# Differential attention on 8 cores: direct keys for half of the heads, absorbed queries for the other half

**Trace summary.** One profiled execution on the slowest core, in us unless ns is written; L12 is line 12 of the kernel. 1 busy time (PEld: TensorE's weight loads), 2 busy tenths in 40 slices (PEclk: granted clock), 3 DMA queues, 4 the chain that ended last, 5 costly groups with the idle time before them and its releaser, 6 DMA issues.

```text
span 726.8 us, 8727 instructions; the slowest of 8 cores (719.8 to 726.8 us)
## 1 busy us (share of the span) xinstructions
PE 617.2 (85%) x3320; PEld 536.4 (74%) x3320; DVE 526.0 (72%) x589; ACT 313.6 (43%) x393; POOL 167.3 (23%) x96
## 2 busy tenths in 40 slices
PE   4454555547999999999999999998899999997994
PEld 2333343336898999899998889986799999996783
DVE  0787778876666666666665789858889877787976
ACT  4422222234443334333332322464666555547762
POOL 0000000000121222111113997423133223243002
PEclk9977666767999999999999999999999999999997
DMA  7999999999544333444332323442799888847692
GB/s 185 345 339 314 344 345 343 343 317 333 181 151 145 145 121 130 141 146 145 130 118 74 106 77 110 161 157 82 267 312 306 303 276 268 291 160 282 196 349 92
DMA packets 34459, 156.79 MB, mean 216 GB/s; under 512 B 3953, under 2 KB 4209, under 8 KB 21873
## 3 DMA queue, kind: packets, MB, share of 16 engines
q1 hardware_dynamic: 34418, 156.23, 64.3%
HBM read 155.16 MB, written 1.05 MB: 215 GB/s over the span
## 4 chain that ended last, share of the span: by engine, by line
PE 67%; DMA 16%; DVE 10%; ACT 3%; issue 2%; POOL 1%; ACTq 0%; POOLq 0%; DVEq 0%
PE psA L1081 26%; DMA ada<-ada_T 16%; PE psA L1133 13%; PE psB L1066 7%; PE psB L1230 6%; PE psB L1109 6%; PE psA L1250 5%; DVE ada L809 3%; PE psA L1143 1%; DVE wv_lo L721 1%; PE psA L1174 1%; DVE hT_lo L734 1%; DVE wq_lo L721 1%; DVE z L937 1%; DVE tT_lo L721 1%
## 5 line engine op out<-in xcount | busy, mean ns | idle before, releaser
L1081 PE MATMUL psA<-hT_hi,q_tilde_hi 128*128 128x512 f32 (+5 forms) x384 | 113.6, 350 | 4.5 <-DVE q_tilde_lo L721 1.6
L1081 PE MATMUL psA<-hT_hi,q_tilde_lo 128*128 128x512 f32 (+5 forms) x384 | 110.2, 341 | 0.0
L969 POOL TENSOR_TENSOR x_square_sum<-x_square_sum,x_squares 128x1024 f32<-128x1024 f32 x15 | 35.8, 2386 | 323.1 <-ACT x_squares L482 323.1
L1081 PE MATMUL psA<-hT_lo,q_tilde_hi 128*128 128x512 f32 (+5 forms) x384 | 110.1, 341 | 0.0
L762 DVE TENSOR_TENSOR scores<-psA,scores 128x1024 f32<-128x1024 f32 (+3 forms) x96 | 71.4, 751 | 46.3 <-PE psA L1081 46.3
L809 DVE SCALAR_TENSOR_TENSOR ada<-ada,c_row 128x2048 f32<-128x2048 f32 x32 | 73.2, 2287 | 23.4 <-DMA ada<-ada_T 23.4
L1158 PE MATMUL psA<-wq_hi,hq_hi 128*128 128x512 f32 x60 | 30.0, 649 | 69.5 <-DVE hq_lo L721 69.5
L476 ACT ACTIVATE q_tilde_hi<-psB 128x512 fp32r<-128x512 f32 x64 | 38.2, 598 | 107.3 <-PE psB L1066 107.3
L1081 PEld LDWEIGHTS psA<-hT_hi,q_tilde_hi 128*128 128x128 f32 x384 | 68.0, 189 | 13.9 <-issue 4.4
L1158 PEld LDWEIGHTS psA<-wq_hi,hq_hi 128*128 128x128 f32 x60 | 16.8, 309 | 79.8 <-issue 77.0
L1081 PEld LDWEIGHTS psA<-hT_lo,q_tilde_hi 128*128 128x128 f32 x384 | 70.4, 188 | 6.5 <-issue 0.2
(11 more groups left out here) (147 smaller groups left out, 1247.1 us busy)
## 6 DMA issues: line engine op xcount, KB each, us to landing
ada<-ada_T SPq DMA_DIRECT2D x32, 1024.0 KB, 15.9
wv_raw<-w_vo SPq DMA_DIRECT2D x32, 1024.0 KB, 6.4
wk<-w_k SPq DMA_DIRECT2D x32, 512.0 KB, 5.0
wg_raw<-w_g SPq DMA_DIRECT2D x64, 256.0 KB, 3.6
ada_gate<-ada_T SPq DMA_DIRECT2D x16, 1024.0 KB, 6.8
wq_raw<-w_q SPq DMA_DIRECT2D x15, 1024.0 KB, 17.4
xT<-x_T SPq DMA_DIRECT2D x16, 512.0 KB, 3.5
x_cols_raw<-x_cols SPq DMA_DIRECT2D x16, 512.0 KB, 7.9
```

The source lines that it names most:

```text
L1081: last = nc.tensor.matmul(psA[:, to:to + c1 - c0], qt[m][a][:, kk, jb * P:(jb + 1) * P], hT[(2 * g + kk) % 4][b][:, c0:c1], start=(kk == 0 ...
```

**Timings so far.**

| what | value |
|---|---|
| time, median of 3 runs | 730.14 us (730.1 to 730.64) |
| the profiled execution's own time, and its span | 728.59 us, 726.8 us |
| busy PE / DVE / ACT / POOL | 617.2 / 526.0 / 313.6 / 167.3 us |
| chain of waits by engine | PE 67%, DMA 16%, DVE 10%, ACT 3% |
| three groups of score products (L1081) | 113.6 + 110.2 + 110.1 us busy, 384 matmuls each |
| absorbed queries (L1066) | x512, 275 ns one |
| split of a 128x512 gate weight, ACT / DVE (L506 / L721) | 632 / 931 ns |

**Reference program.**

```python
# x (1, 1024, 2048), c (1, 2048), all f32; H = 8 heads, dk = 128, dv = 256
shift, scale, gate = split(silu(c) @ ada_w + ada_b, 3)
h = rmsnorm(x, norm_g) * (1 + scale) + shift
q, k, v, g = split(h @ w_in, [2048, 4096, 6144])     # q, k: 8 heads x 2 maps x 128
s = (q * dk**-0.5) @ k.T - slope[h] * dist           # for each head and map, causal
p = softmax(s)
attn = p[:, :, 0] - lam * p[:, :, 1]                 # lam from four vectors of 128
o = rmsnorm(attn @ v, subln_g) * (1 - lam_init) * silu(g)
out = rmsnorm(x + gate * (o @ w_out), final_g)
```

**Modification.** Heads 0 to 3 (8 of the 16 head maps) get keys: `w_kd` (8 MB) is streamed in the front, 32 key steps of 24 matmuls (128x128 by 512) project gain * x for all 1024 rows. x is kept on chip for this (16 slices of 512 KB). The scale is streamed in the first 16 key steps, the shift in the last 16. The queries come after that, in 32 steps of 6 matmuls, and the scores of the 8 direct maps, one plain fp32 product each, are put between their last steps. Heads 4 to 7 keep the absorbed queries; their two maps share one tile of 128 rows, so that there are 8 units in place of 16, with 8 gate steps each, and x is loaded a second time. The map combination and the transpose of these heads become one product with a small mixing matrix; the direct heads are transposed as they are.

```diff
-UNITS = 2 * GROUPS          # 16
-G_UNIT = 4
+UNITS = KT // 2             # 8
+G_UNIT = 8
+HD = H // 2
+MAPS = 2 * HD
+KSTEPS = 2 * KT
+SUM_AT = 1
+SPREAD_AT = (5, 7)
+TURN_Q_AT = KT + 2
+DIRECT_AT = {KT + 5 + 2 * j: j for j in range(6)}
...
+            for k in range(2, KT):
+                load_xT(k)
+                load_ada(k)
+                load_wkd(k)
             for k in range(KT):
...
+                load_ada(KT + k)
+                load_wkd(KT + k)
+                if 6 <= k < 6 + WQ_SLOTS:
+                    load_wq(k - 6)
...
         @block.scalar
...
+            def split_wq_hi(e):
+                act.wait_ge(wq_loaded[e % WQ_SLOTS], 16 * (e // WQ_SLOTS + 1))
+                if e < 2:
+                    wait_k_step(act, KSTEPS - 2 + e)
+                else:
+                    wait_q_step(act, e - 2)
+                nc.scalar.activation(wq[e % 2][0][:], wq_raw[e % WQ_SLOTS][:], ACT.Copy).then_inc(wq_hi_ready, 1)
...
             for k in range(KT):
+                split_wkd_hi(k)
+                round_xT(k)
+                square_x(k)
...
+            for k in range(KT):
+                split_wkd_hi(KT + k)
+                round_xT(KT + k)
                 if k == 0:
+                    take_keys(0)
+                    take_keys(2)
+                act.wait_ge(mod_ready, KT + k + 1)
                 if k >= 2:
                     act.wait_ge(hq_lo_ready, k - 1)
                 nc.scalar.activation(hq_full[k % 2][:], own_T[:, k, :], ACT.Identity, scale=gain[:, k:k + 1], bias=shift[:, k:k + 1]).then_inc(hq_full_ready, 1)
                 act.wait_ge(hq_full_ready, k + 1)
                 nc.scalar.activation(hq[0][:, k, :], hq_full[k % 2][:], ACT.Copy).then_inc(hq_hi_ready, 1)
...
         @block.vector
...
             for k in range(KT):
+                dot_ada(k)
+                dve.wait_ge(mod_dotted, k + 1)
+                nc.vector.tensor_scalar(gain[:, k:k + 1], ...).then_inc(mod_ready, 1)
+                split_wkd_lo(k)
+                split_xT_lo(k)
...
+            for k in range(KT):
+                split_wkd_lo(KT + k)
+                split_xT_lo(KT + k)
+                if k == 0:
+                    take_keys(1)
+                    take_keys(3)
+                dot_ada(KT + k)
+                dve.wait_ge(mod_dotted, KT + k + 1)
                 nc.vector.tensor_tensor(shift[:, k:k + 1], ...).then_inc(mod_ready, 1)
                 split_hq_lo(k)
...
         @block.tensor
...
+            def key_step(e):
+                p, k = divmod(e, KT)
+                pe.wait_ge(wkd_lo_ready, e + 1)
+                pe.wait_ge(h_lo_ready, e + 1)
+                for i in range(4):
+                    m = 4 * p + i
...
+                    for j, (a, b) in enumerate(PASSES):
+                        for n in range(2):
+                            last = nc.tensor.matmul(map_ps(m)[:, n * BANK:(n + 1) * BANK], wkd[e % 2][a][:, i * P:(i + 1) * P], h_slot(e)[b][:, n * BANK:(n + 1) * BANK],
+                                                    start=(k == 0 and j == 0), stop=(k == KT - 1 and j == 2))
...
+            def direct_scores(m):
...
+                for n in range(2):
+                    last = nc.tensor.matmul(direct_ps(m)[:, n * BANK:(n + 1) * BANK], qT[:, m, :], kd[m][:, n * BANK:(n + 1) * BANK], start=True, stop=True)
+                last.then_inc(d_ps, 1)
...
+            def transpose_direct(h):
+                pe.wait_ge(d_attn, h + 1)
+                if h == 0:
+                    pe.wait_ge(qt_lo_ready, 4 * UNITS)
+                else:
+                    pe.wait_ge(dT_lo_ready, 2 * h)
+                for kt in range(NKT):
+                    last = nc.tensor.transpose(psB[:, kt * P:(kt + 1) * P], scd[2 * h][:, kt * P:(kt + 1) * P], ident[:])
...
+            for e in range(KSTEPS):
+                key_step(e)
+            for e in range(KSTEPS):
+                query_step(e)
+                if e == SUM_AT:
+                    sum_squares()
+                if e in SPREAD_AT:
+                    spread_rstd(SPREAD_AT.index(e))
+                if e == TURN_Q_AT:
+                    transpose_q(0)
+                if e in DIRECT_AT:
+                    direct_scores(DIRECT_AT[e])
+            direct_scores(6)
+            transpose_q(1)
+            direct_scores(7)
...
-            for u in range(UNITS - 2):
+            for u in range(UNITS - 1):
```

More of the change, by code:

```diff
@@ L50, with score_offset @@
 JB_ORDER = (7, 0, 6, 1, 5, 2, 4, 3)
[L51 to L63, removed]
+UNIT_WORK = (("s", 0), ("g", 0), ("q", 0), ("e", 0), ("s", 1), ("s", 2), ("g", 1), ("h", 0), ("q", 1), ("v", 0), ("l", 0), ("g", 2), ("e", 1), ("s", 3), ("s", 4),
+             ("g", 3), ("q", 2), ("c", 0), ("g", 4), ("e", 2), ("s", 5), ("s", 6), ("h", 1), ("g", 5), ("q", 3), ("l", 1), ("v", 1), ("g", 6), ("e", 3), ("s", 7), ("c", 1), ("g", 7))
+SUM_AT = 1
+SPREAD_AT = (5, 7)
+TURN_Q_AT = KT + 2
+DIRECT_AT = {KT + 5 + 2 * j: j for j in range(6)}
+LAST = (7, 6, 5, 4, 3, 2, 1, 0)
+LAST0 = 8 * (UNITS - 1)
+MIX_LAG = 3
+WEIGH_PLACE = 9
+DRAIN = len(LAST) + 5
 PASSES = ((0, 0), (0, 1), (1, 0))
-def score_offset(m, jb):
-    return m * P * JB * (JB + 1) // 2 + P * jb * (jb + 1) // 2
+def score_offset(jb):
+    return P * jb * (jb + 1) // 2
 def attn_row(jb, kt):
@@ L82, in last_gate_steps, with tile_before, map_slope @@
 def last_gate_steps(place):
-    first = G_UNIT * (UNITS - 2)
+    first = G_UNIT * (UNITS - 1)
     return range(first, G_STEPS)[2 * place:2 * place + 2]
[L89 to L103, removed]
+def tile_before(jb):
+    return LAST0 - 8 + JB_ORDER.index(jb)
+def map_slope(m):
+    return 2.0 ** (-8.0 * (m // 2 + 1) / H)
 def chunks_of(width):
@@ L169, in build_program @@
     rstd_row = at("rstd_row", 8, [P, S])
[L170 to L173, removed]
+    xs = [at(f"x_keys{i}", 12 + 4 * i, [P, S]) for i in range(2)]
+    wk = [at(f"wk{i}", 20 + 4 * i, [P, PAIRS, P]) for i in range(WK_SLOTS)]
     qT = at("qT", 44, [P, 2 * H, P])
+    mix = at("mix", 3.6875, [P, (H - HD) * QJ + 1])
     hq = [at(f"hq_{v}", 60 + 8 * j, [P, KT, P], F32R) for j, v in enumerate(("hi", "lo"))]
@@ L231, in build_program @@
     ada_loaded = [sem(f"ada_loaded{i}") for i in range(4)]
-    xT_loaded = [sem(f"xT_loaded{i}") for i in range(X_SLOTS)]
-    wq_loaded = [sem(f"wq_loaded{i}") for i in range(3)]
-    wq_last_loaded = [sem(f"wq_last_loaded{c}") for c in range(CH)]
+    xT_loaded = [sem(f"xT_loaded{i}") for i in range(3)]
+    xs_loaded = [sem(f"xs_loaded{i}") for i in range(2)]
+    wkd_loaded = [sem(f"wkd_loaded{i}") for i in range(3)]
+    wq_loaded = [sem(f"wq_loaded{i}") for i in range(WQ_SLOTS)]
+    ahead_loaded = sem("ahead_loaded")
     wk_loaded = [sem(f"wk_loaded{i}") for i in range(WK_SLOTS)]
@@ L292, in qt_ps_view, with aT_mixed, aT_mixed_ps, aT_direct @@
         return bank(psB, qt_bank(n)).rearrange("p (h b q) -> p h b q", h=H // 2, b=JB)
[L294 to L299, removed]
+    def aT_mixed(part, jb):
+        r0 = attn_row(jb, 0)
+        return aT[part][:, r0:r0 + jb + 1, jb % (JB // 2), HD * QJ:P]
+    def aT_mixed_ps(jb):
+        return bank(psB, 2 + (JB - 1 - jb) % 2)[:, 0:(jb + 1) * HD * QJ].rearrange("p (k q) -> p k q", k=jb + 1)
+    def aT_direct(part, h, half):
+        return aT[part][:, attn_row(4 * half, 0):attn_row(4 * half, 0) + 4 * half + 4, :, h * QJ:(h + 1) * QJ]
+    def aT_direct_ps(half):
+        return bank(psB, 0, 2).rearrange("p (k b q) -> p k b q", k=NKT, b=JB)[:, 0:4 * half + 4, 4 * half:4 * half + 4, :]
+    def map_ps(m):
+        return bank(psA if m % 4 < 2 else psB, 2 * (m % 2), 2)
+    def direct_ps(m):
+        return bank(psB, 2, 2) if m % 2 == 0 else bank(psA, 0, 2)
+    def h_slot(e):
+        return hT[e % 4]
+    def wait_k_step(engine, e):
+        p, k = divmod(e, KT)
+        if k == KT - 1:
+            engine.wait_ge(k_done, 4 * (p + 1))
+        else:
+            engine.wait_ge(k_stepped, (KT - 1) * p + k + 1)
+    def wait_q_step(engine, e):
+        c, k = divmod(e, KT)
+        if k == KT - 1:
+            engine.wait_ge(q_done, c + 1)
+        else:
+            engine.wait_ge(q_step, (KT - 1) * c + k + 1)
     def w_out_or_v(i):
@@ L318, in in_unit @@
                 yield kind, 4 * (u + 1) + i
[L319 to L328, removed]
+            elif kind == "g":
+                yield kind, G_UNIT * u + i
+            elif kind in "hl" and u + 1 < UNITS:
+                yield kind, 2 * (u + 1) + i
+            elif kind == "e" and u < 2:
+                yield kind, 4 * u + i
+            elif kind == "v" and 1 <= u < 3:
+                yield kind, 2 * (u - 1) + i
+            elif kind == "c" and 2 <= u < 4:
+                yield kind, 2 * (u - 2) + i
     with es, nc.Block() as block:
@@ L334, in load_xT, with load_ada, load_wkd, load_wq @@
             def load_xT(k):
[L335 to L341, removed]
+                if k >= KT - 2:
+                    sp.wait_ge(own_ssq_ready, 1)
+                elif k == KT - 3:
```

(202 more changed lines are left out.)

575 lines of the change are left out of this document (295 added, 280 removed).

**After the run.** The edit cost 17.0% of the run time.

The changed kernel takes 855.13 us (853.9 to 862.91), the kernel before 730.12 us in the same runs: ratio 1.170 (95% interval 1.168 to 1.173), 125 us slower. The forecast was 734 us. In some executions one die runs at a lower clock and takes some per cent longer; the ratios leave these out, the medians do not.

What follows compares the result with a forecast made beforehand. Front bound by TensorE or VectorE, then by rings; units by TensorE. First scores near 310 us plus 192 us of units and drain put weighing near 504 us, as before; small stalls made it 734 us, range 708 to 760.

Steps and rivals of the forecast that it cites:

- a draw: Whole kernel: weighing of x starts near 504 us, as before; 734 us predicted, slower 0.53, faster 0.41, within 0.2% 0.06.
- Everything behind 504 us: From the start of the weighing of x: claimed to stay as it is, so the change must win before it.
- Each remaining unit takes 22.1 us: Units: 19.35 us each before, plus four more gate steps, 2.75 us; VectorE about 20 us busy in each.
- Seven units and a drain of about 37 us: First scores to weighing: seven units take 155 us, the drain 37 us, so weighing starts 192 us after first scores.
- First scores near 310 us: End of front: keys end near 230 us, then 70 us of query steps with direct scores, 10 us of transposes and absorbed queries.
- The first 16: Front, first 16 key steps: bound by TensorE or VectorE alike, 5.6 us each, from 25 to about 117 us.
- The last 16: Front, last 16 key steps: a ring through ScalarE and VectorE, about 6.8 us each, keys ending near 230 us.
- query steps and direct scores: Front, after the keys: two weight buffers make a ring of about 4 us for two steps; 70 us with direct scores.
- The way to the other side: Front: two rings nearer TensorE's sums (176 us key steps, 59 us queries and direct scores); first scores 285, kernel 705 us; faster 0.41.

Runs made afterwards that it cites:

- all three edits: Changed kernel with gate dots back in their step, unit x loads later, GpSimd's square sums and key scaling cut to 8 columns: mean 736.4 us, ratio 1.010.

**Why the prediction was wrong.**

The prediction called a draw (734 us, 708 to 760); the kernel took 855 us. The main cause is not the new work but the order of transfers in SyncE's one queue: two orders that came with the change cost 92 of the 125 us. With both mended and all the work done the kernel took 763.4 us, 33 us over the kernel before.

- **"Everything behind 504 us", the start of the weighing of x, "stays as it is": false, and the largest miss.** The change also moved the dot of each gate piece (VectorE's product of a piece of `ada_w` with silu(c)) one step of the weighing later. That dot frees the buffer that the next gate piece is loaded into, and the x columns of the next step are issued behind this load. So each step became a ring: dot 2.3 us, transfer of x columns 5.6 to 7.8 us, scaling on GpSimd 1.9 us, split on ScalarE 1.06 us and VectorE 1.2 us, then the next dot, 13.6 us in place of 9.45 us. Undoing that move alone took the kernel from 855.1 to 804.3 us; making it alone in the kernel before took that from 729.8 to 781.4 us. The moved lines were in the full diff (the cut printed above leaves them out), and the prediction costed no part of the kernel behind the weighing's start.
- **Each remaining unit takes 22.1 us: nearly right for the engines, wrong for the kernel.** Once the queue was mended, units took 22.8 us on average, several of them 21.9 us. In the changed kernel they took 29.1 us on average, because the load of an x slice waits for a split in the middle of the unit and holds up the gate weights behind it, twice a unit. With only these loads moved later the kernel took 818.0 us, 37 us less. The prediction looked at VectorE (90% busy) as the danger; it never asked what stands behind what in the queue.
- **Seven units and a drain of about 37 us, so that weighing starts 192 us after the first scores: nearly right for the engines.** It was 197 us with both queues mended, the 5 us more being the units'; 235 us as the change stood.
- **First scores near 310 us: 29 us too early.** They started at 339 us. The key steps ended at 235 us where 230 was forecast, but by two misses that mostly cancel, which is luck. The first 16 were put at 5.6 us each and most took 7.27 us: while GpSimd adds the squares of x, a dot on VectorE takes 4.49 us and not 2.29 us. The last 16 were put at 6.8 us each and took 6.2 us. The other 24 us lie between the last key step and the first scores, 104 us where 80 were forecast (70 for query steps and direct scores, 10 for transposes and absorbed queries). There GpSimd's scaling of the keys lengthens the splits of the query weights on VectorE: four in a row stand in the chain with 12.3 us, and one alone takes 1.23 us. With both of GpSimd's groups cut to 8 columns and the granted clock at 1.00 in the key steps, the keys ended 20 us earlier (at 214 to 215 us, on two cores) and the stretch behind them still took 95 us. Two things that the prediction had not put in stand in the chain there: a transfer issued only behind the last key step, with what waits for it (14 us, see below), and the direct scores, with which two query steps take 5.83 us and not about 4. With both queues mended, leaving out GpSimd's two groups took the kernel from 763.4 to 736.4 us on average. The mean durations that the prediction used for the front came from a front in which GpSimd was idle (0.00 us busy from 20 to 183 us).
- **The way to the other side, rings closer to TensorE's own sums, first scores at 285 us and 705 us in all,** was reached in no run. Even without GpSimd's two groups the first scores came at 309 to 322 us.

Was the draw right after all? No run that does all the work shows it: with both queues mended the kernel is 4.7% slower than the one before, just outside the forecast's range. Only without GpSimd's two groups did it come near (736.4 us, ratio 1.010; 732.1 to 734.2 us where every core had a mean granted clock of 0.97 or more). That this is close to 734 us bears out the sums of TensorE's work in the units, and for the rest it is luck.

What stays open: of the 33 us that are left with both queues mended, 22 to 31 us, by the clock, are GpSimd's, and the rest was not separated. Whether GpSimd costs this only by the longer operations on VectorE, or in part by its own time, was not tried apart. A late transfer (the keys' bias), a third order in SyncE's queue, is issued only when the last key step is done; it holds up GpSimd, then the diagonal on VectorE and the query steps, stands with them in the chain from 235 to 249 us and was not tried by itself.

**What to carry to other kernels.**

A queue of transfers is an engine with one list: when an operation that frees a buffer moves later, or a load with a late wait is put in, everything behind it in the list is late too, so each such wait has to be followed to what stands behind it, in the parts that "do not change" above all. Sums of busy time forecast the units to 3%, and missed 92 us of order. A duration read where GpSimd is idle does not hold where GpSimd runs beside VectorE on SBUF. And what an overlap costs depends on what would be the limit without it: GpSimd's two groups cost 31 us where TensorE had its full clock, and 22 us where it had not.

**What the runs showed of the hardware.**

- Two instructions that read SBUF, one on GpSimd (2.55 us) and one on VectorE (2.29 us alone), started 0.21 us apart took 4.49 us on VectorE: as long as the rest of GpSimd's operation (2.34 us) and VectorE's own 2.29 us together, to within 0.14 us. So VectorE's ran after GpSimd's, and not beside it at half speed.
- The granted clock of a stretch of key steps was 0.81 on six cores, and 1.00 and 0.97 on the other two, in one execution of the kernel with both queues mended (40 to 120 us, cores 0 and 6):

```profile
40.00:120.00 80.00, 72.33 (x266) 56.66 (x266) 72.19 (x56) 29.13 (x33) 27.84 (x11) 0.81 0.81 279
...
40.00:120.00 80.00, 62.72 (x266) 48.68 (x265) 72.20 (x56) 28.78 (x34) 28.01 (x11) 1.00 0.78 269
```

  Both did the same 266 matmuls, since VectorE set their pace, so here the clock cost nothing; with GpSimd light and TensorE never idle it cost 0.8 us a key step. 0.81 is neither of the two levels of 1.2 and 2.4 GHz and no mean of them over a long stretch: with all three edits core 3 had 0.81 in each 5 us from 45 to 125 us. 12 matmuls of 512 columns took 3.15 us on a core at 0.81 against 2.73 us at full clock. The same key steps ran at 1.00 on all eight cores in the profiled execution of the changed kernel, and at 1.00 on cores 0 to 3 and 0.81 on cores 4 to 7 in that with the gate dots put back. In every run the cores went in pairs (0 and 1, 2 and 3, and so on): the mean clocks of the two of a pair were never more than 0.016 apart, while pairs of one die differed by up to 0.05. The Trainium skill, "TensorE: Matmul & The Clock Gate", section "Part 1: The HAM clock gate", has a limit at 13/16 of the clock when three or more cores of a die run dense matmuls. The value fits the 0.81 seen here. The rest does not, and the measurement decides: in the kernel before all eight cores ran at a granted clock of 1.00 from 183 to 460 us, TensorE busy 273 of 277 us, and in the execution of the rows above core 6 ran at 1.00 while cores 4 and 5 of its die ran at 0.81.
